# The inner norms' turns ahead of the last residual sum, its last tile in halves, and output banks waited for one by one

## What was changed

In inner norms 1, 2 and 3 TensorE turns tiles 0 to 2 in all banks but the one that still holds the last tile's sum, before that sum has been added, and then the three blocks of that bank. The last tile's first half is squared early, the second half after the sum; its mean is made from both parts, and the tile is scaled in two halves, each with a signal of its own. The four copies of gate `gs1` now stand together ahead of the weight splits, and `so0` waits for each of its four banks by itself.

```diff
+        def act_add_norm(act, n, xnb, wname):
+            def square(t, c0, c1, at_):
+                return act.activation(xnb[:, t, c0:c1], X[:, t, c0:c1], ACT.Square, accum_out=small[:, at_:at_ + 1])
+
+            for t in range(T - 1):
+                act.wait_ge(x_res, XRES(n, t))
+                square(t, 0, D, t).then_inc(n_ss, 1)
+                if t == 0:
+                    square(T - 1, 0, 512, 59)
+            act.wait_ge(x_res, XRES(n, T - 1))
+            square(T - 1, 512, D, T - 1).then_inc(n_ss, 1)
+            for c in range(DC):
+                act.wait_ge(n_tr, DC * n + c + 1)
+                act.activation(HTh[:, c, :], ps[:, c, :], ACT.Identity, scale=col(wname, c)).then_inc(n_hi, 1)
...
+        def XN(n):
+
+            return T * n + max(n - 1, 0)
...
-        def dve_add_norm(dve, n, xnb, wname, name, s_):
+        def dve_add_norm(dve, ch, n, xnb, wname, name, s_):
...
                 if t:
                     norm_scale(dve, n, t - 1, xnb)
-                norm_mean(dve, n, t)
-            norm_scale(dve, n, T - 1, xnb)
+                if t < T - 1:
+                    norm_mean(dve, n, t)
+                if t == 1:
+
+                    ch.mark(dve.tensor_scalar(small[:, 60:61], small[:, 59:60], 1.0 / D, EPS, ALU.mult, ALU.add))
+            dve.wait_ge(n_ss, T * n + T)
+            ch.wait()
+            dve.scalar_tensor_tensor(small[:, 3 + T:4 + T], small[:, T - 1:T], 1.0 / D, small[:, 60:61], ALU.mult, ALU.add
+                                     ).then_inc(n_ms, 1)
+            dve.wait_ge(n_rstd, T * n + T)
+            for hf in range(2):
+                cc = slice(512 * hf, 512 * hf + 512)
+                dve.tensor_scalar(xnb[:, T - 1, cc], X[:, T - 1, cc], small[:, 7 + T:8 + T], None, ALU.mult).then_inc(n_xn, 1)
             norm_rest(dve, n, wname)
...
+        def pe_add_norm(pe, n, xnb, last):
+
+            def turn(t, c):
+                return pe.transpose(ps[:, c, t * P:(t + 1) * P], xnb[:, t, c * P:(c + 1) * P], ident[:, :])
+
+            pe.wait_ge(x_res, 8 * n - 1)
+            for t in range(T - 1):
+                pe.wait_ge(n_xn, XN(n) + t + 1)
+                for c in range(DC):
+                    if c != last:
+                        turn(t, c)
+            pe.wait_ge(x_res, 8 * n)
+            for t in range(T - 1):
+                turn(t, last)
+            for c in range(DC):
+                if c % 4 == 0:
+                    pe.wait_ge(n_xn, XN(n) + T + c // 4)
+                turn(T - 1, c).then_inc(n_tr, 1)
...
-            pe_norm(pe, 2, xn2, [(x_res, 16)])
+            pe_add_norm(pe, 2, xn2, 3)
...
                 if b:
                     pe.wait_ge(m_s, 4)
-                else:
-                    pe.wait_ge(b2c, 40)
-                pe_features(pe, U[f"so{b}"], 4, 1, ysh, ysl)
+                pe_features(pe, U[f"so{b}"], 4, 1, ysh, ysl, free=None if b else (b2c, 36))
...
             w.upto(U["ro0"] + 8)
-            w.beside(U["ro1"] + 4, [copy(gs[1][:, j, :], ps[:, 4 + j, :], "gs1", ACT.Sigmoid) for j in range(4)])
+            for j in range(4):
+                copy(gs[1][:, j, :], ps[:, 4 + j, :], "gs1", ACT.Sigmoid)()
+            w.upto(U["ro1"] + 4)
```

More of the change, by code:

```diff
@@ L652, in ACT_B2 @@
             U = FIRST
-            act_norm(act, 2, xn2, "nmix2")
+            act_add_norm(act, 2, xn2, "nmix2")
             def copy(dst, src, name, func=ACT.Copy, after=()):
@@ L738, in DVE_B2 @@
             U = FIRST
-            dve_add_norm(dve, 2, xn2, "nmix2", "down1", 0)
+            dve_add_norm(dve, ch, 2, xn2, "nmix2", "down1", 0)
             w.upto(U["rq"] + 8)
@@ L972, in PE_MOE @@
             U = FIRST
-            pe_norm(pe, 3, xn3, [(x_res, 24)])
+            pe_add_norm(pe, 3, xn3, 7)
             for u in range(2):
@@ L1080, in turn @@
             def turn(t):
-                pe.wait_ge(n_xn, 4 * T + t + 1)
+                pe.wait_ge(n_xn, XN(4) + t + 1)
                 if t >= 2:
@@ L1120, in ACT_MOE @@
             w.upto(FIRST["ple0"] + 2)
-            act_norm(act, 3, xn3, "nffn2")
+            act_add_norm(act, 3, xn3, "nffn2")
             w.upto(MOE_AT)
@@ L1203, in DVE_MOE @@
             U = FIRST
-            dve_add_norm(dve, 3, xn3, "nffn2", "mo1", 1)
+            dve_add_norm(dve, ch, 3, xn3, "nffn2", "mo1", 1)
             dve.wait_ge(unit_used, U["wr"] + 2)
@@ L1406, in POOL_MOE @@
             for t in range(T):
-                pool.wait_ge(n_xn, 3 * T + t + 1)
+                pool.wait_ge(n_xn, XN(3) + t + 1 + t // (T - 1))
                 pool.dma_start(xg_d[t * P:(t + 1) * P, :], xn3[:, t, :]).then_inc(xg_st, 16)
@@ L1762, in _ @@
             pe_tokens_last(pe, U["out1"] + 12, 1, MIXh1, MIXl1, 4)
-            pe_norm(pe, 1, xnF, [(x_res, 8)])
+            pe_add_norm(pe, 1, xnF, 7)
             u = U["up0"]
@@ L1998, in _ @@
             w.upto(U["up0"] + 4)
-            act_norm(act, 1, xnF, "nffn")
+            act_add_norm(act, 1, xnF, "nffn")
             w.upto(U["up0"] + 8)
@@ L2371, in _ @@
             w.upto(U["up0"] + 4)
-            dve_add_norm(dve, 1, xnF, "nffn", "out1", 1)
+            dve_add_norm(dve, ch, 1, xnF, "nffn", "out1", 1)
             w.upto(U["up0"] + 8)
```

## What the kernel has to compute

```python
def rms_norm(x, w):
    y = x * lax.rsqrt(jnp.mean(x * x, axis=-1, keepdims=True) + EPS)
    return y * w

# first block
x = x + concat([ssd_mixer(...), fox_mixer(...)]) @ w_out
hf = rms_norm(x, norm_ffn_w)                        # inner norm 1
x = x + conv_gated_mlp(hf, ...)
# second block
h = rms_norm(x, mix_norm_g)                         # inner norm 2
z = h @ w_in                                        # split into rq, rk, rv, rg, sq, ..., gate_r, gate_s
y_r = (silu(rg) * head_group_norm(retention(...))) @ w_ret_o
y_s = sliding_window_gqa(...) @ w_swa_o
x = x + (sigmoid(gate_r) * y_r + sigmoid(gate_s) * y_s) @ w_out
x = x + hierarchical_moe(rms_norm(x, ffn_norm_g))   # inner norm 3
x = x + sigmoid(rms_norm(x, ple_gate_norm_g) @ w_ple_gate) * rms_norm(p @ w_ple, ple_norm_g)
```

## The kernel as it stood

| | |
|---|---|
| median of 3 runs | 1599.53 us (1599.07 to 1600.67) |
| the profiled execution: own time, span | 1598.81 us, 1596.6 us |
| TensorE busy | 1526.9 us, 96% of the span |
| VectorE busy | 805.9 us, 50% |
| ScalarE busy | 616.0 us, 39% |
| chain that ended last, by engine | PE 88%, DVE 7%, ACT 3%, issue 1%, DMA 1% |
| turns of the norms (L459) in that chain | 1% |

### One profiled run, no edit

One profiled execution on the slowest core, in us unless ns is written; L12 is line 12 of the kernel. 1 busy time (PEld: TensorE's weight loads), 2 busy tenths in 40 slices (PEclk: granted clock), 3 DMA queues, 4 the chain that ended last, 5 costly groups with the idle time before them and its releaser, 6 DMA issues.

```text
span 1596.6 us, 20967 instructions
## 1 busy us (share of the span) xinstructions
PE 1526.9 (96%) x7452; PEld 1107.6 (69%) x7452; DVE 805.9 (50%) x1465; ACT 616.0 (39%) x1174; POOL 142.3 (9%) x160
## 2 busy tenths in 40 slices
PE   7999999989999999999999999999997999999958
PEld 6777788845887888888887888877884333333337
DVE  4957765687235566655324346763645222222256
ACT  5656543477224545553224323554336000000033
POOL 1014200010000000000000002000010122222110
PEclk9999999999999999999999999999997999999979
DMA  5433243210332333333333322321363999999441
GB/s 206 128 85 98 81 116 96 79 60 28 93 93 86 99 99 93 98 99 94 98 99 93 99 67 92 94 79 54 97 233 125 414 410 400 385 385 380 173 177 53
DMA packets 93408, 232.93 MB, mean 146 GB/s; under 512 B 15632, under 2 KB 15888, under 8 KB 89104
## 3 DMA queue, kind: packets, MB, share of 16 engines
q1 hardware_dynamic: 79872, 209.75, 38.7%
q0 software_dynamic: 13168, 21.87, 4.2%
q10 hardware_dynamic: 288, 0.23, 0.0%
HBM read 282.05 MB, written 16.84 MB: 187 GB/s over the span
## 4 chain that ended last, share of the span: by engine, by line
PE 88%; DVE 7%; ACT 3%; issue 1%; DMA 1%; POOL 0%; SPq 0%; DVEq 0%; ACTq 0%; POOLq 0%
PE ps L350 21%; PE ps L352 21%; PE ps L351 21%; PE ps L1035 11%; PE ps L1054 5%; PE ps L1017 1%; DVE acc L2073 1%; ACT Pb L1962 1%; PE ps L459 1%; DVE lo L345 1%; PE ps L1738 1%; PE ps L1596 1%; PE ps L1726 1%; PE ps L1712 1%; DVE Pb L2315 1%
## 5 line engine op out<-in xcount | busy, mean ns | idle before, releaser
L345 DVE TENSOR_TENSOR lo<-raw,hi 128x512 fp32r<-128x512 f32 x288 | 198.4, 711 | 296.1 <-ACT hi L335 295.9
L335 ACT ACTIVATE hi<-raw 128x512 fp32r<-128x512 f32 x288 | 176.6, 632 | 389.1 <-PE ps L352 388.7
L350 PE MATMUL ps<-HTh,lo 128*128 128x512 f32 x688 | 269.9, 392 | 5.7 <-DVE HTl L423 3.6
L352 PE MATMUL ps<-HTh,hi 128*128 128x512 f32 x688 | 267.9, 389 | 0.0
L351 PE MATMUL ps<-HTl,hi 128*128 128x512 f32 x688 | 267.8, 389 | 0.0
L350 PEld LDWEIGHTS ps<-HTh,lo 128*128 128x128 f32 x688 | 129.1, 188 | 35.5 <-issue 3.6
L352 PEld LDWEIGHTS ps<-HTh,hi 128*128 128x128 f32 x688 | 129.2, 188 | 27.3
L351 PEld LDWEIGHTS ps<-HTl,hi 128*128 128x128 f32 x688 | 129.2, 188 | 26.1
L350 PE MATMUL ps<-hi,HTl 128*128 128x512 f32 (+1 forms) x352 | 138.7, 394 | 0.5 <-ACT zs L1832 0.4
L352 PE MATMUL ps<-hi,HTh 128*128 128x512 f32 (+1 forms) x352 | 134.9, 383 | 0.0
L351 PE MATMUL ps<-lo,HTh 128*128 128x512 f32 (+1 forms) x352 | 134.9, 383 | 0.0
(11 more groups left out here) (388 smaller groups left out, 2490.3 us busy)
## 6 DMA issues: line engine op xcount, KB each, us to landing
raw<-in_wstream SPq DMA_DIRECT2D x384, 256.0 KB, 2.7
slot<-in_wexp SPq DMA_DIRECT2D x64, 1024.0 KB, 14.4
slot<-in_wexp SPq DMA_DIRECT2D x16, 2048.0 KB, 15.3
cum<-cum_d POOLq DMA_DIRECT2D x16, 256.0 KB, 3.7
fcb<-fc_d POOLq DMA_DIRECT2D x16, 256.0 KB, 3.6
YG<-ye_d SPq DMA_DIRECT2D x4, 1024.0 KB, 8.6
X<-in_x SPq DMA_DIRECT2D x4, 512.0 KB, 5.7
xg_d<-xn POOLq DMA_DIRECT2D x4, 512.0 KB, 4.2
```

The source lines that it names most:

```text
L335: act.activation(hi[:, i % RING, :], raw[:, i % RING, :], ACT.Copy).then_inc(hi_ready, 1)
L345: dve.tensor_tensor(lo[:, i % RING, :], raw[:, i % RING, :], hi[:, i % RING, :].bitcast(F32), ALU.subtract).then_inc(lo_ready, 1)
L350: pe.matmul(o, al, bh, start=start, stop=False)
L352: return pe.matmul(o, ah, bh, start=False, stop=stop)
```

## Measured

About level: a run takes 0.24% less time than it did.

The changed kernel takes 1595.20 us in the median of 20 runs (1594.05 to 1599.26), against 1599.16 us for 20 runs of the kernel before. The ratio is 0.9976, with a 95% interval of 0.9970 to 0.9983: 3.8 us less, between 2.7 and 4.8.

What follows compares the result with a forecast made beforehand. At each inner norm the chain from the last tile's residual sum to the next projection's first matmul was taken as the bound; 2.4 us from three norms plus 1.26 from gates, 3.7 us, gave 1595.8 us, between 1594.5 and 1597.6.

Steps and rivals of the forecast that it cites:

- the change shortens both: At each inner norm, squaring and scaling of the last tile shorten, and TensorE's early turns do not hold back the gain.
- The norm's term: At each of the three inner norms, from last residual sum to next projection's first matmul: 0.8 us less, 2.4 us together.
- The square of half a tile: Last tile of each norm: squaring only half after the sum takes about 0.55 us instead of 1.06, some 0.5 less.
- The first half's scaling: Last tile of each norm: first four turns can go after about 0.4 us instead of 0.75, some 0.35 less.
- The turns did keep out of the way: First inner norm: TensorE done with tiles 0 to 2 near 485.5 us, before the last tile's first half at about 485.7.
- The added half square and the added small operation: At the norms: the extra half square and small VectorE operation fall into idle time of those engines.
- The gates' term: Apart from the norms: TensorE's 1.26 us wait for the fourth gate copy goes, with copies back to back.
- the sum of 3.7 us: Whole kernel: gains of the three norms (2.4 us) and of the gate copies (1.26 us) together.
- The way to the other side: MoE gather shifts against expert weights; its first-tile wait grows beyond the gain: about 1603 us; slower by over 0.2%: 0.05.

## Afterwards

### Why the prediction was right, and where its terms were off

**The main cause.** Two things that the change did took TensorE's waiting time away: 0.69 us at each of three norms, from the last residual sum to the first matmul of the next projection (5.51 us before, 4.83 after), because tiles 0 to 2 are turned early and the last tile is squared and scaled in halves; and 1.57 us ahead of the projection `so0`, which had waited for the fourth of four gate copies. That is 3 x 0.69 + 1.57 = 3.6 us. Measured were 3.8 us (2.7 to 4.8) out of 1599. The prediction said 1595.8 us, 3.7 less than the 1599.53 us of three runs; 1595.20 were measured, against 1599.16 in 20 runs.

**Two limbs that end together.** Two strands of work, or limbs, must end before the first matmul behind a norm: the turns on TensorE, and the statistics of the last tile (square, mean, root, scaling). The prediction held that the change shortens both; it took the gain from the statistics, and from the turns that they do not hold it back. The runs bear this out, and show what it did not say: that neither gives the gain alone. Before, TensorE had loaded its weights for the turns of tiles 0 to 2 and then waited for 0.18 us until the last tile was scaled: the statistics ended last, by that little. With the early turns alone (the last tile squared and scaled whole) the first matmul came 5.58 us after the sum (0.07 later than before) and the kernel took 1599.41 us against 1599.07. With the halves alone (all turns after the last sum) it came after 5.35 us (0.16 earlier, about the 0.18 us by which the statistics had been longer), and the kernel took 1598.18 us. Both together gave 4.83 us and 1596.43 us. 0.16 less and 0.07 more do not add up to 0.68 less: each limb hid the gain of the other.

**The norm's term was too large.** It was put at 0.8 us a norm and is 0.69. The square of half a tile was put at about 0.55 us instead of 1.06; it takes 0.64, so the mean comes 0.42 us earlier and not 0.5. The first half's scaling was put at about 0.4 us instead of 0.75; it takes 0.50 in the chain, and the first bank is taken 0.26 us earlier and not 0.35. Half the columns took more than half the time in both: 0.64 of 1.06 us, and 0.50 of 0.75. For an instruction with immediate scale and bias the Trainium skill (ScalarE: Activation LUTs, section What ACT_TABLE_LOAD costs) gives 186 ns and 0.833 ns a column, which as an estimate makes 613 ns for 512 columns and 1039 ns for 1024; this trace agrees within 5%, with 0.64 and 1.06 us.

**The turns did keep out of the way.** The prediction had TensorE done with the first three tiles about 0.2 us before the last tile's first half is scaled. In the trace its weight loads stood idle for 0.36 us there. The added half square and the added small operation fell into idle time, as the prediction had it: ScalarE still stood idle for 0.96 us before its next square, and VectorE for 0.60 us before the sum that follows.

**The gates' term was too small.** It was put at 1.26 us, the idle time that the trace gives to the wait. The gap between the starts of the two matmuls around it was 1.65 us, against 0.23 when nothing waits, so 1.42; and the first matmul after the wait ran on slowly (0.34 us to the next start, 0.23 otherwise). With the gate lines changed alone, the stretch from the first to the third norm was 1.57 us shorter, and the kernel took 1598.26 us. The idle time of a row is counted from the modelled end of a matmul, which overlaps the next start: the row has 0.39 us for a matmul whose successor starts after 0.23. That the sum of 3.7 us came so near is in part luck: the three norms gave 0.3 us less than was put, the gates 0.3 more. The copies now end 6.6 us ahead of `so0`, so a wait for all four would have been over by then too; the waits bank by bank were not tried apart from the moved copies, and this trace shows no need of them.

**The way to the other side did not come.** The first gather of the experts' rows was waited for 5.66 us before and 5.50 after, not longer:

```profile
1228.36 1.97 PE L1017 MATMUL ps<-ident,XE 128*128 128x128 f32 x8 [5.66 <-DMA XE<-xg_d,sidx]
...
1226.45 1.97 PE L1066 MATMUL ps<-ident,XE 128*128 128x128 f32 x8 [5.50 <-DMA XE<-xg_d,sidx]
```

**What one pair of profiles could not show.** The two profiled spans are only 1.3 us apart. In the profile after, the code ahead of norm 1, which is the same in both, took 1.01 us longer, and the code from the first matmul behind norm 3 to the end took 1.32 us longer (399.97 us against 398.65). Part of the latter is the clock: 32 small matmuls of the routing took 1.95 us instead of 1.14, at a granted clock of 0.50 instead of 1.00.

```profile
1221.56 1.14 PE L1007 MATMUL ps<-rowof,hot 128*64 128x48 f32 x32 [1.51 <-DVE rowof L1298]
...
1218.99 1.95 PE L1056 MATMUL ps<-rowof,hot 128*64 128x48 f32 x32 [3.14 <-DVE rowof L1347]
```

In the kernel before (first line) the clock had fallen earlier, among the projection's matmuls ahead of these (0.57 from 1212.43 to 1216.43 us), and TensorE then waited 1.51 us for VectorE. In the changed kernel those matmuls ran at full clock, TensorE waited 3.14 us, and the clock fell at the routing. The routing began 23.61 and 23.66 us after the first matmul behind the norm, so the faster projection ahead of it gained nothing. The kernel with both norm parts and the old gates shows the same (a wait of 3.13 us, 1.48 us for the 32 matmuls, 399.75 us to the end). The kernels with the gates, the early turns or the halves alone waited 1.50 to 1.53 us there, needed 1.14 us for the 32 matmuls, and took 398.64, 399.28 and 398.59 us to the end. Each of these is one profile. The timed runs show no loss of that kind: 2.9 us less for the norms (1.6 to 4.3), where the traces of the norms give 2.1. Whether the earlier norm now and then costs clock in the routing stays open.

### What to carry to other kernels

When two engines feed the same step and their waits end within some tenths of a microsecond of each other, price them together: here one cut gave nothing, the other 0.16 us, and both 0.69. The chain of waits named only one of the two, here the one that ended first. What the engine at which they meet waited just before that point (TensorE's weight loads, 0.18 us) is the most that cutting the later limb alone could give, and cutting the earlier one alone gave nothing. For a wait between matmuls, take the distance between the starts on both sides, less the usual one, and not the idle time that stands in the row.

### What had not been expected of the hardware

The last residual sum of the first inner norm, ahead of which the code is the same in all six kernels up to that norm itself, began between 483.07 and 486.75 us in the six profiles: 3.7 us, as much as the whole change. The granted clock is where to look. The kernel with only the gate lines changed was the latest; busy time by stretch has for it, in the attention of the first block (columns: stretch, its length, busy time of TensorE, its weight loads, VectorE, ScalarE and GpSimd, then the granted clock, the share of the DMA engines and GB/s):

```profile
320.00:324.00 4.00, 2.79 (x21) 1.31 (x20) 3.42 (x16) 2.78 (x9) 0.00 (x0) 1.00 0.25 66
324.00:328.00 4.00, 3.86 (x27) 2.23 (x28) 2.68 (x12) 1.79 (x8) 1.06 (x2) 1.00 0.46 130
328.00:332.00 4.00, 1.64 (x11) 0.93 (x10) 4.00 (x17) 3.14 (x10) 0.00 (x0) 0.86 0.00 1
332.00:336.00 4.00, 4.00 (x16) 2.17 (x14) 1.40 (x6) 2.94 (x12) 1.07 (x2) 0.50 0.42 136
336.00:340.00 4.00, 4.00 (x22) 1.65 (x22) 3.96 (x15) 1.52 (x4) 0.00 (x0) 0.79 0.00 1
```

and for the kernel before:

```profile
328.00:332.00 4.00, 2.27 (x18) 1.63 (x20) 3.22 (x16) 4.00 (x14) 0.52 (x1) 1.00 0.01 4
332.00:336.00 4.00, 4.00 (x24) 1.58 (x26) 3.17 (x9) 2.33 (x9) 0.55 (x2) 1.00 0.48 133
336.00:340.00 4.00, 3.62 (x31) 2.41 (x28) 3.96 (x19) 3.21 (x10) 0.00 (x0) 1.00 0.00 0
```

After a stretch in which TensorE was busy for 1.64 of 4 us, the clock fell to the lower level (1.2 GHz, 0.50), and TensorE did 16 matmuls in the next 4 us; in the kernel before it stayed at 2.4 GHz (1.00), and TensorE did 24. From one turn of `q` ahead of the attention (311.30 us, before 310.38) to the last 16 matmuls with `v` (391.20, before 387.51) it took 79.90 us against 77.13, so 2.8 of the 3.7 us were lost there, and the other 0.9 ahead of it. A fall does not always cost time: in the changed kernel the clock was 0.57 between 324 and 328 us, after a stretch in which TensorE was busy for 2.90 of 4 us, and the same piece took 77.10 us. Why the clock falls where it does is not shown. A gain of 0.2% is therefore read from the distance between two marks inside a trace, where the clock did not differ between them (1.00 in every stretch of 5 us from norm 1 to norm 3 in all six traces), and from the median of many runs, but not from two spans. The Trainium skill (TensorE: Matmul & The Clock Gate, Part 1: The HAM clock gate) says that the number of matmuls at the lower clock at the start of a kernel differs between its runs; these traces have such a difference in the middle, between kernels with the same code up to there.
